# One GpSimd wait in a hybrid SSD and attention layer: the final norm's weight is waited for at its first use

**Profiler page.** The page is one execution under the profiler, slowest core; times in us unless marked ns, Lnnn a source line. Parts: engine busy times, 40 slices in busy tenths (PEclk is TensorE's granted clock), DMA queues, the critical chain, the costliest instruction groups (busy, mean ns, idle before and its releaser), DMA issues.

```text
span 1726.7 us, 53256 instructions; the slowest of 8 cores (1715.1 to 1726.7 us)
## 1 busy us (share of the span) xinstructions
PE 1482.2 (86%) x15728; PEld 1004.9 (58%) x15728; DVE 1225.1 (71%) x2959; ACT 1172.7 (68%) x2638; POOL 665.8 (39%) x839
## 2 busy tenths in 40 slices
PE   0598888898888898898888857699999999999995
PEld 0477777677777777777677733344444444444442
DVE  2467675457777777777777765588878888788873
ACT  4476666548788787888787764466666666666663
POOL 2011010012222222222222221477776777777774
PEclk9799999999999999999999977799999999999997
DMA  8789995337898999988977699567767776677753
GB/s 230 202 220 263 278 283 129 93 84 146 185 191 198 207 195 187 196 191 191 182 171 156 154 239 238 152 171 187 176 162 185 179 181 167 178 179 184 175 157 94
DMA packets 488916, 316.62 MB, mean 183 GB/s; under 512 B 417696, under 2 KB 424192, under 8 KB 487936
## 3 DMA queue, kind: packets, MB, share of 16 engines
q1 hardware_dynamic: 488640, 313.22, 76.7%
HBM read 139.60 MB, written 72.88 MB: 123 GB/s over the span
## 4 chain that ended last, share of the span: by engine, by line
PE 49%; issue 12%; ACT 10%; DVE 9%; DMA 9%; SPq 8%; POOL 1%; DVEq 1%; ACTq 0%; POOLq 0%
PE PJ L514 19%; PE PJ L1483 8%; PE PJ L1501 5%; PE QP L659 3%; PE QP L1542 3%; SPq L410 3%; ACT P L835 2%; PE QP L581 2%; DMA pT<-P 2%; DVE Lt L1691 2%; SPq L480 2%; DMA xf<-x 2%; PE QP L1529 1%; PE PX L681 1%; DMA stg<-w_in 1%
## 5 line engine op out<-in xcount | busy, mean ns | idle before, releaser
L514 PE MATMUL PJ<-hT,w_sb 128*128 128x256 bf16 x4128 | 495.8, 275 | 22.6 <-ACT xpad L802 9.7
L514 PEld LDWEIGHTS PJ<-hT,w_sb 128*128 128x128 bf16 x4128 | 399.8, 98 | 89.4 <-issue 31.5
L835 ACT ACTIVATE P<-LG,nm 128x384 bf16<-128x384 f32 (+1 forms) x512 | 306.9, 601 | 124.8 <-DVE nm L1084 110.4
L1084 DVE CUSTOM_DVE_ANT_0 LG<-QP,biasQ_sb,nsk 128x384 f32<-128x384 f32 (+1 forms) x512 | 290.8, 608 | 119.4 <-PE QP L659 114.8
L1501 PE MATMUL PJ<-wo,catT 128*128 128x512 bf16 x1024 | 245.1, 383 | 5.8 <-DMA catT<-catbf 5.8
L1483 PE MATMUL PJ<-wzg,hTc 128*128 128x512 bf16 x1024 | 246.6, 384 | 0.0
L1691 DVE SCALAR_TENSOR_TENSOR Lt<-QP,CBm 128x512 bf16<-128x512 f32 x256 | 175.7, 686 | 59.6 <-ACT QP L1602 50.3
L1501 PEld LDWEIGHTS PJ<-wo,catT 128*128 128x128 bf16 x1024 | 99.0, 98 | 119.9 <-issue 12.1
L1483 PEld LDWEIGHTS PJ<-wzg,hTc 128*128 128x128 bf16 x1024 | 98.5, 98 | 116.3 <-issue 11.5
L1602 ACT ACTIVATE QP<-QP 128x512 f32<-128x512 f32 x256 | 148.8, 582 | 15.9 <-PE QP L1542 15.8
L659 PE MATMUL QP<-KTz,QT 128*128 128x384 bf16 (+2 forms) x672 | 136.6, 293 | 19.2 <-DVE nm L1084 15.8
(11 more groups left out here) (159 smaller groups left out, 2970.6 us busy)
## 6 DMA issues: line engine op xcount, KB each, us to landing
xf<-x SPq DMA_DIRECT2D x64, 512.0 KB, 5.7
xr<-x SPq DMA_DIRECT2D x32, 512.0 KB, 5.2
out<-fin SPq DMA_DIRECT2D x32, 512.0 KB, 3.3
os<-ob SPq DMA_DIRECT2D x31, 512.0 KB, 5.3
oc<-os SPq DMA_DIRECT2D x31, 512.0 KB, 5.5
stg<-w_in SPq DMA_DIRECT2D x24, 512.0 KB, 6.4
xbcs<-xbcT SPq DMA_DIRECT2D x32, 384.0 KB, 3.1
xbc<-xbcs SPq DMA_DIRECT2D x32, 384.0 KB, 4.4
```

The costliest lines, as they stand in the source:

```text
L514: m = pe.matmul(out[:, c * 256:(c + 1) * 256].rearrange("p (a b) -> p a b", a=2), w_sb[:, kc, col + c * 128:col + (c + 1) * 128], hT[t % 3 ...
L835: ac.activation(P4[g % 3][:, (q % 2) * 2 + par, c0:384], LG[q % 4][:, par, c0:384], AF.Exp, scale=-1.0, bias=nm[m % 2][:, h:h + 1], accum_ ...
L1084: dv.tensor_tensor_reduce(out=LG[q % 4][:, par, c0:384], in0=QK[2 * (q % 2) + par][:, c0:384], in1=biasQ[:, h, c0:384], scale=-1.0, scalar ...
```

**Timings so far.**

| what | us |
|---|---|
| median of three runs | 1731.38 (1730.57 to 1735.46) |
| the profiled execution's own time | 1727.83 |
| its span, slowest core (core 2) | 1726.7 |
| spans of the eight cores | 1715.1 to 1726.7 |
| busy: TensorE matmul | 1482.2 (86%) |
| busy: VectorE | 1225.1 (71%) |
| busy: ScalarE | 1172.7 (68%) |
| busy: GpSimd | 665.8 (39%) |
| GpSimd's wait for `FG` in cores 0, 2 and 5 | 30.5, 30.3, 30.7 |
| ScalarE idle ahead of its first square of `oc`, at 1092.05 | 10.40, ended by GpSimd's `oc` |
| TensorE idle before its matmul at 1094.80 | 12.45, ended by VectorE's `Lt` |

**Task.**

```python
h = rms_norm(x, norm_in_g)
proj = jnp.einsum('bsd,de->bse', h, w_in)
z, xbc, dt_raw, q, k, v, ga = jnp.split(proj, PROJ_SPLITS, axis=-1)
xbc = silu(conv(xbc) + conv_b)               # xs, Bm, Cm
y = ssd(fwd) + rev(ssd(bwd)) + d_skip * xh
y_ssd = rms_norm(y * silu(z), ssd_norm_g)    # per group
o = windowed_gqa(qh, kh, vh, rel_bias, sink)
y_attn = rms_norm(o * silu(ga), attn_norm_g)
out = x + jnp.einsum('bse,ed->bsd', concat([y_ssd, y_attn]), w_out)
return rms_norm(out, final_norm_g)
```

**Change tried.** The wait on the semaphore `s_fg` is taken out of the head of GpSimd's forward program and put into iteration 2, directly ahead of the first product that reads `FG`. Nothing else changes.

```diff
         po.memset(Sst[:], 0.0).then_inc(s_sz, 1)
         po.memset(Sbf[0][:], 0.0).then_inc(s_Sc2, 1)
         po.wait_ge(s_sz, 3)
-        po.wait_ge(s_fg, 16)
         for i in range(NTH + 2):
             b = i % 2
...
             if i >= 2:
                 po.wait_ge(s_fs, i - 1)
+                if i == 2:
+                    po.wait_ge(s_fg, 16)
                 po.tensor_tensor(fin[b][:], fin[b][:], FG[:], ALU.mult).then_inc(s_fin, 1)
```

**Predicted.** The prediction took TensorE to bound most of both passes, but not the seam between them, where GpSimd waits for FG. Its sum was 1731.4 - 10.7 = 1720.7 us; it forecast 1720.5 us, range 1716.5 to 1725.

**Outcome.** Change in run time: -0.55%.

The changed kernel takes 1722.84 us (median of 5 runs, 1721.89 to 1726.79), the kernel before 1733.65 us in the same comparison (5 runs, 1730.57 to 1735.46). The ratio is 0.9945 with a 95% interval of 0.9928 to 0.9961: about 9.5 us less (6.8 to 12.5 by the interval). The medians are 10.8 us apart; the ratio is that of the means.

What follows compares the result with a forecast made beforehand.

Steps and rivals of the forecast that it cites:

- VectorE's wait as the one on the chain that ends last: At the seam between the passes, VectorE's first y waits 10.92 us for GpSimd's sums, on the chain that ends last.
- 30.33 us are not the gain: At the head of GpSimd's forward program, its 30.33 us wait for FG was claimed not to be the gain.
- 10.9 us for y: At the seam, VectorE's first y was to start at 1082.45 instead of 1093.37, a shift of 10.9 us.
- 0.2 us for ScalarE's square of oc: At the seam, ScalarE's square and the exponentials behind it must fit in the same place, so 10.7 was taken, not 10.9.
- The clock's extra 1.7 us: After TensorE's stall, eight matmuls took 3.41 us, later 1.73 us; a shorter pause may save that 1.7 us.
- Loads still under way, 1 or 2 us: Transfers of wo, FG and the next hTc still run when the forward pass resumes, and may delay it 1 or 2 us.
- The slower side: TensorE shifts into sparse low-clock stretches, 1.7 us per eight-matmul group; ten give about 1738; chance of over 0.3% slower 0.02.
- behind y the work is the same: After VectorE's first y the work was claimed unchanged, with TensorE carrying the shift to the end of the span.

**Why the prediction was right, and which of its steps were off.**

The forecast was 1720.5 us (1716.5 to 1725), and 1722.84 us were measured. It was 10.7 us off a kernel before of 1731.4 us, which gives 1720.7; that the forecast says 0.2 less is not explained in it. In the comparison the kernel before took 1733.65 us, so 2.3 us of the distance lie in the start of the sum and not in its terms.

**What cost the time.** Before the change GpSimd stood 30.33 us, up to the landing of the final norm's weight FG, at the head of its forward program, ahead of a state decay, a gate product (oc) and two sums that do not read FG. In all eight cores VectorE's first y, which reads the first of these sums, started 5.6 us after the landing. That is the decay (1.90 us), the gate product (2.12 us), the first sum (about 1.3 us) and the hand-over. VectorE idled 10.45 to 13.22 us for it, 11.8 us in the mean. After the change y starts 15.7 us after the forward pass's first matmul and not 27.5 us, and has no wait ahead of it. The ratio is 0.9945 (0.9928 to 0.9961), about 9.5 us. That the landing's lateness is the cause is shown by a kernel that left the wait where it was and only loaded FG ahead of the output weights: 0.9934 (0.9907 to 0.9960).

**VectorE's wait as the one on the chain that ends last.** The prediction said so, and this reading was wrong. In core 2 the printed chain goes from FG's landing through GpSimd's own gate product (at 1089.79), two sums (1091.90), product of y (1094.30) and a small power (1095.46) to ScalarE, and VectorE's y, at 1093.37, is not in it. The size came out nearly right because y ran beside the second sum and was ready 0.2 us before GpSimd's product of it, so that both moved together when the whole wait went.

**30.33 us are not the gain.** This was right. The longest wait in that part of the trace was mostly harmless, since GpSimd's inputs were not ready earlier: after the change it idles 9.9 us for the attention output and 7.5 and 3.7 us for VectorE's products, in core 7. The gain was read from the engine behind it, as 1093.37 - 1082.45 = 10.9 us.

**10.9 us for y.** The mechanism was right and the size too small for most cores, because it came from one. Core 2, the slowest, had a wait of 10.92 us, and the mean of the eight is 11.8. In the traces y moved by 27.54 - 15.67 = 11.9 us. The slowest core of one execution is not the slowest of the next (core 2, then core 7), so the mean over cores is the better term.

**0.2 us for ScalarE's square of oc.** The prediction took 10.7 in place of 10.9 us, since this square and the exponentials behind it have to fit into the same place. It measured 0.4 us: from VectorE's y to the next tile's first matmul of the gate projection (z) it is 7.35 us in every core before, and 7.74 us in six cores and 7.83 us in one after. The product of decay and scores behind y (Lt) waits 0.31 us for the exponentials, which stand behind the square in ScalarE's order. The eighth core has 8.75 us, 0.81 us of it a wait for a late load. So the two terms, 10.9 and 0.2 us, were both too small, and their errors work against each other. Together the stretch lost 11.3 us. The end of the kernel moved by 9.5 (6.8 to 12.5) in the comparison, which holds both 10.7 and 11.3. Whether 1 or 2 us were given back in the rest of the forward pass stays open; one profile each cannot show it.

**The clock's extra 1.7 us.** This step failed. The prediction held it possible that a shorter pause of TensorE would let the next tile's first eight matmuls run at full clock. They took 3.53 us in the mean of the cores before and 3.58 us after, where eight at the full clock take 1.89 us. They do not stand right behind the long pause. A few small matmuls and a second pause lie between, 3.05 or 3.06 us in every core before, and the change leaves it: 3.05 us in four cores and 3.36 us in four. Only the first pause got shorter, from 12.0 to 14.8 us down to 1.8 us. The granted clock, full ahead of these pauses, fell to 0.50 of 2.4 GHz all the same and was there in all eight cores when the eight matmuls started. The Trainium skill, page "TensorE: Matmul & The Clock Gate", section "HAM oscillation — how this bites in real kernels", describes this pattern for waits on DMA: waits between short bursts of matmuls send the clock down, and the next burst starts slow. The trace agrees, with 3.41 us for eight matmuls right after the sparse stretch and 1.73 us for the next eight.

**Loads still under way, 1 or 2 us.** This came in a small form: one core of eight waited 0.81 us for the next tile's input. Moving FG's 512 KB out of the way as well did not remove it (two cores then waited, 1.67 and 1.36 us) and changed nothing in the time (0.9939, 0.9919 to 0.9959, beside 0.9945).

**The slower side.** Its mechanism was further sparse stretches at the low clock, and they did not come. Behind the first y the seam has one slow group of eight before and one after, and from the next tile's z to the end it takes 624.0 and 624.8 us.

**One late landing holds a chain of places.** With the wait put behind the gate product and ahead of the sums, 4.5 us were won (0.9974). With it behind the sums and ahead of GpSimd's next product, the stretch up to the next tile's z lost 6.7 us (time 0.9951, 0.9934 to 0.9968). With the wait out of GpSimd's first iteration the stretch was 11.3 us shorter. In the second of these VectorE's first y was as early as with the change, and a wait of 7.34 us came up in ScalarE instead, and behind it a longer pause of TensorE, 5.9 to 10.3 us in place of 3.05. The prediction's "behind y the work is the same" held to 0.4 us for the full change, because GpSimd's next product no longer waits either; for a wait moved only a little it would have been wrong.

**What to carry to other kernels.**

A wait at the head of an engine's program holds all that the engine does, so it belongs at the first instruction that reads the data, or its load ahead of larger ones; here the one alone was worth 9.5 us, the other 11.4 us (6.9 to 16.1), and both together 10.6 us, which their intervals do not tell apart. The Trainium skill, page "DMA: Bandwidth & Descriptors", section "Rules for kernel authors", says the same: issue a transfer early, compute, and wait on its semaphore late; these runs agree, with 0.9945 for waiting late and 0.9934 for loading early. What such a wait costs is not its length but landing plus the work queued behind it, minus the time at which the engine that needs this work is ready. There can be more than one such engine, and it should be read in all cores.

**What was not expected of the hardware.**

The same 512 KB took 4.7 us in the mean from issue to landing when they were issued ahead of the 4 MB of output weights, and 13.4 us behind them (5.4 to 10.1 and 8.6 to 22.0 us from the origin).

TensorE's granted clock fell after short pauses too. With the change, TensorE ran its small matmuls at 1.00, idled 1.83 us, and in core 7 the clock was 1.00 up to 1096 us and 0.50 from 1096.5 us, ahead of the second pause of 3.05 us. In four of the eight cores it fell so early, in the other four (those with 3.36 us) within the second pause. The next eight matmuls took 3.58 us, as slow as behind pauses of 12 to 15 and 3.05 us before (3.53 us).

The start of the forward pass, ahead of anything that the change touches, spread over 10.0 us in the cores of one execution (1056.2 to 1066.2) and 15.9 us in another (1062.7 to 1078.6). That is as much as the whole effect, so the spans of two single profiles, 1726.7 and 1725.7 us, would have said that the change did nothing.
